# Neighbourhood attention in query tiles of 16 columns by 8 rows, with values and position bias laid out anew by DMA

## The chip, the core and the metric

The kernel runs on one core of a Trainium2 chip. A core has five engines, each with its own instruction stream that runs in order: TensorE (PE in the rows; its weight loads are shown apart, as PEld), VectorE (DVE), ScalarE (ACT), GpSimd (POOL) and SyncE (SP). They meet through semaphores. SP, ACT and POOL can also issue DMA transfers, which 16 DMA engines carry out. The metric is the device time of one execution in microseconds, as the median of several runs.

## What is computed

The reference is a chain of four mixer layers followed by a diffusion block, all in fp32, over 512 tokens of width 1024. The change touches the neighbourhood attention of that last block. The 512 tokens are a grid of 8 rows by 64 columns; there are 8 heads of width 64. A query attends, in one softmax, to the grid keys of its window (all 8 rows, 16 columns around its own, clamped at the edges), with a position bias, and to all 256 context keys.

```
col_start = clip(col - 8, 0, 48)                       # 16 columns per query column
col_in = (col[None] >= col_start[:, None]) & (col[None] < col_start[:, None] + 16)
s_loc = einsum('bqhd,bkhd->bhqk', q_r, k_b) * scale + bias    # bias = rpb[h, row diff, column diff]
s_loc = where(band_mask, s_loc, NEG_INF)
s_ctx = einsum('bqhd,bchd->bhqc', q_r, k_ctx) * scale
p = softmax(concatenate([s_loc, s_ctx], -1))
out = p[..., :band] @ v_b + p[..., band:] @ v_ctx
```

## The kernel before

The whole chain is one program. Stages are separated by `meet()`: each of PE, DVE, ACT and POOL drains, adds to one semaphore (`stage_over`) and waits until all four have done so. Weights come as 2 MB slots through a ring of two buffers, issued by SP. Activations stay in SBUF, token features on partitions (`hF`, `xF`) or tokens on partitions, depending on the stage.

Three places matter here.

**After the first convolution layer** (at about 210 us): PE multiplies by the output weights (`project_out("a_out0")`, two slots of four banks of 8 matmuls). DVE adds each bank to the residual (`add_residual`), ACT squares the sum (`norm("b")`, line 917), DVE adds the squares up (`add_square`), one PE matmul sums over partitions, ACT takes the root (line 919), and DVE scales the input of the next layer, for which PE waits.

**The input projections of the last block** (`project_many("d_q", ...)`, about 1513 to 1790 us): 38 groups of 8 matmuls; ACT takes each group out of PSUM (`take_many`, line 1128): first the queries `D_QF`, then keys `D_KF` (512 grid and 256 context keys), values `D_V` (6 tiles of 128 keys), then gates. `spatial()` follows with 8 matmuls and ends in a `meet()`. POOL has nothing to do meanwhile: it is at that same `meet()` from the end of `conv_parts("a_in1")` on.

**`neighbourhood()`**: 8 heads, each with 4 query tiles of 128 tokens (two grid rows of 64 columns). Per tile:
- PE `scores` (lines 645, 646): queries against all 512 grid keys, into one bank, and against the 256 context keys, into another.
- DVE `bias` (1752 to 1758): adds the bias to the 512 grid scores and takes their maximum in one instruction, takes the maximum of the context scores, joins both, scales by -0.125.
- ACT `exps` (1153, 1155): exponentials of both parts with their sums, into `D_P`.
- PE `turn` (654): six 128x128 transposes of `D_P`; ACT `move` (1162, 1163) copies them to `D_PT`.
- PE `values` (663): six matmuls of `D_PT` with `D_V`; DVE `finish` divides once per head.

PE runs two tiles ahead with the scores: turn of tile n, scores of n+2, values of n-1. POOL copies the queries and keys of each head to `D_QS` and `D_KS` (2091), loads the head's bias from HBM (`in_rpb`, 512 KB, line 2097), adds the column mask and multiplies by 8 (2101, 2104). It does this one head ahead; the first head's bias is made after the meeting that ends `spatial()`. In the trace each fp32 matmul of `scores` and `values` is two PE records; a transpose is one.

After it, `turn_branches` transposes the result back and ACT and DVE copy it to `hF`.

Of the kernel before, what the change touches and what calls it, by code (L numbers as in the profile page):

```python
# [63 lines left out]
def build(nc, wstream, cols_d, const_d, rows_d, pos_d, x_d, ctx_d, rpb_d, ws_d, out_d):  # L64
# [10 lines left out]
    with ExitStack() as ctx:  # L75
# [93 lines left out]
        def alone(eng):  # L169


            eng.sem_inc(passed, 1)
# [6 lines left out]

        def lat_dst(m, t):  # L180
            return C_LAT[:, t, 0:416] if m == 0 else C_LAT[:, t, 416:672]
# [74 lines left out]
        D_V = area(5120, 6, S)  # L256
# [6 lines left out]
        D_QS = area(20480, S)  # L263
        D_KS = area(21000, S + CTX)
        D_WS = area(30720, GROUPS, P)
        D_BIAS = area(25600, 2, 1024)
        D_P = area(27648, 2, S + CTX)
        D_PT = area(29184, 2, S + CTX)
        D_O = area(30720, NT, S)
        D_M = area(0, KT, S)  # L270
        na_st = small[:, 0:48].rearrange("p (u s t) -> p u s t", u=2, s=6)
# [62 lines left out]
        def _(pe):  # L334
# [287 lines left out]
            def spatial():  # L622
                ready, mixed = signal("vn_ready"), signal("gm_mixed")
                pe.wait_ge(signal("d_q_taken"), len(in_groups()))
                pe.wait_ge(signal("ws_in"), 16)
# [6 lines left out]
            def neighbourhood():  # L632

                copied, scored = signal("n_copied"), signal("n_scored")
# [3 lines left out]
                def scores(h, u, qt, start=False):  # L638
                    q, k = D_QS[64 * u:64 * u + 64, :], D_KS[64 * u:64 * u + 64, :]
                    if qt == 0:  # L640
                        pe.wait_ge(copied, 2 * h + 2)
                    if not start:
                        pe.wait_ge(weighed, 8 * h + 2 * qt - 3)
                    b = 2 * (qt % 2)
                    pe.matmul(bank[:, b, :], q[:, qt * P:(qt + 1) * P], k[:, 0:S], start=True, stop=True)
                    pe.matmul(bank[:, b + 1, 0:CTX], q[:, qt * P:(qt + 1) * P], k[:, S:S + CTX],
                              start=True, stop=True).then_inc(scored, 1)

                def turn(h, qt, start):
                    pe.wait_ge(weighed, 8 * h + 2 * qt + 2)  # L650
                    if not start:
                        pe.wait_ge(moved, 8 * h + 2 * qt)
                    for kt in range(6):
                        mm = pe.transpose(bank[:, 4 + kt // 4, (kt % 4) * P:(kt % 4 + 1) * P],
                                          D_P[:, qt % 2, kt * P:(kt + 1) * P], ident)
                    mm.then_inc(turned, 1)

                def values(h, u, qt, start):
                    pe.wait_ge(moved, 8 * h + 2 * qt + 2)
                    if qt == 0 and not start:  # L660
                        pe.wait_ge(taken, h - 1)
                    for kt in range(6):
                        mm = pe.matmul(bank[:, 6 + u, qt * 64:(qt + 1) * 64], D_PT[:, qt % 2, kt * P:(kt + 1) * P],
                                       D_V[:, kt, ds(h * 64, 64)], start=(kt == 0), stop=(kt == 5))
                    mm.then_inc(summed, 1)

                def body(h, u, first_head, opening, last):
                    for qt in range(NT):
                        turn(h, qt, first_head and qt == 0)
                        if qt < 2:  # L670
                            scores(h, u, qt + 2)
                        elif not last:
                            scores(h + 1, 1 - u, qt - 2)
                        if qt:
                            values(h, u, qt - 1, opening)
                        elif not first_head:
                            values(h - 1, 1 - u, NT - 1, False)

# [1639 lines left out]
```

## Time and profile before

| | |
|---|---|
| runs of before | 4001.94, 4004.82, 4045.99 us; median 4004.82 |
| profiled execution | 4024.9 us, span 4023.2 us |
| PE busy | 3653.6 us (91%) |
| DVE, ACT, POOL busy | 1555.2, 924.7, 643.3 us |
| granted TensorE clock, mean | 0.924 of full speed |
| neighbourhood stage | 1797 to 2027 us |

The page gives shares over the whole program. The stage is read from the timeline (start, duration, engine, line, operation, and in brackets the idle time before it and what ended it), from groups of instructions by line, and from tables of busy time by stretch with the granted clock.

### The profile page before, as it was taken

What the parts mean: (1) busy time and instruction counts of PE and PEld (TensorE: products, weight loads), DVE (VectorE), ACT (ScalarE), POOL (GpSimd) and SP (SyncE); (2) the same over time, 40 slices, a digit from 0 to 9 for tenths busy, and PEclk for the clock granted to TensorE, in tenths of its full rate; (3) what the DMA queues carried; (4) which work ended last, traced back from release to release, by engine and by line L of the source; (5) the groups of instructions that cost most, each with busy time, mean ns of one, the idle gap of its engine ahead of it and who ended that gap; (6) DMA issues with size and microseconds to landing.
All of it is one profiled execution on the core that took longest, in us unless ns stands there. A gap on an engine that the chain in (4) does not pass through costs nothing. (4 is left out here: it accounts for less than half of the span.)

```text
span 4023.2 us, 38545 instructions
## 1 busy us (share of the span) xinstructions
PE 3653.6 (91%) x14286; PEld 1996.4 (50%) x14286; DVE 1555.2 (39%) x2687; ACT 924.7 (23%) x1425; POOL 643.3 (16%) x388
## 2 busy tenths in 40 slices
PE   7999989889989999989999895665899999999998
PEld 6844447454455854446754442553344444444443
DVE  4223463316233220002221299997424424423522
ACT  1002025213341011113301231223223212312311
POOL 4600000000003610002101131663001001100100
PEclk9999978999999999995589998787899999999999
DMA  3212110143322221120011331335434334323422
GB/s 134 84 63 84 63 63 0 42 167 114 137 100 73 94 74 52 65 87 27 11 42 63 112 150 73 125 141 188 152 120 141 115 109 151 136 103 127 146 104 83
DMA packets 93926, 393.65 MB, mean 98 GB/s; under 512 B 3728, under 2 KB 69392, under 8 KB 71312
## 3 DMA queue, kind: packets, MB, share of 16 engines
q1 hardware_dynamic: 21744, 302.85, 20.5%
q10 hardware_dynamic: 70944, 85.46, 6.2%
q0 software_dynamic: 1152, 4.19, 0.3%
q8 instruction: 54, 0.88, 0.1%
q14 instruction: 32, 0.26, 0.0%
HBM read 348.45 MB, written 44.04 MB: 98 GB/s over the span
## 5 line engine op out<-in xcount | busy, mean ns | idle before, releaser
L742 PE MATMUL bank<-work 128*128 128x512 bf16 x2048 | 784.8, 383 | 63.8 <-DVE work L1926 38.6
L743 PE MATMUL bank<-work 128*128 128x512 bf16 x2048 | 784.8, 383 | 0.0
L744 PE MATMUL bank<-work 128*128 128x512 bf16 x2048 | 784.5, 383 | 0.0
L742 PEld LDWEIGHTS bank<-work 128*128 128x128 bf16 x2048 | 201.1, 98 | 323.8 <-issue 41.6
L1208 ACT ACTIVATE work<-ring 128x4096 bf16<-128x4096 f32 x65 | 234.9, 3615 | 517.3 <-PE bank L744 467.6
L617 PE MATMUL bank<-hF,ring 128*128 128x512 f32 x768 | 336.0, 600 | 12.4 <-ACT hF L928 11.6
L1915 DVE TENSOR_TENSOR work<-ring,work 128x4096 bf16<-128x4096 f32 x57 | 252.2, 4425 | 199.5 <-ACT work L1208 183.3
L744 PEld LDWEIGHTS bank<-work 128*128 128x128 bf16 x2048 | 202.2, 99 | 247.2 <-issue 9.8
L743 PEld LDWEIGHTS bank<-work 128*128 128x128 bf16 x2048 | 201.9, 99 | 239.9 <-issue 3.6
L1898 DVE TENSOR_TENSOR work<-const,work 128x2048 f32<-128x2048 f32 x64 | 246.8, 3931 | 3.6 <-ACTq L165 3.6
L728 PE MATMUL bank<-work 128*128 128x128 f32 x1024 | 157.2, 326 | 99.3 <-POOL work L2115 99.3
L617 PEld LDWEIGHTS bank<-hF,ring 128*128 128x128 f32 x768 | 147.7, 193 | 199.9 <-issue 195.7
L2147 POOL CAST work<-rs 128x512 f32 x96 | 77.8, 820 | 992.9 <-DVE rs L1951 992.9
L441 PE MATMUL bank<-ring,hF 128*128 128x512 f32 x512 | 221.9, 596 | 1.9 <-ACT work L1011 1.0
L382 PE MATMUL bank<-h_parts,w_parts 128*128 128x512 f32 x512 | 202.8, 396 | 15.5 <-ACT h_parts L937 15.5
L728 PEld LDWEIGHTS bank<-work 128*128 128x128 f32 x1024 | 151.2, 238 | 105.5 <-issue 90.3
L384 PE MATMUL bank<-h_parts,w_parts 128*128 128x512 f32 x512 | 202.4, 395 | 0.0
L2115 POOL TENSOR_TENSOR work<-work 128x2048 f32<-128x2048 f32 x32 | 175.4, 5482 | 139.3 <-DVE work L1898 139.3
L1965 DVE SCALAR_TENSOR_TENSOR xF<-bank,ada,xF 128x512 f32 x32 | 24.0, 750 | 401.0 <-PE bank L744 400.6
L2066 POOL COPY work<-work 128x256 f32 (+3 forms) x32 | 14.5, 453 | 930.3 <-DVEq L165 644.9
L2168 POOL TENSOR_TENSOR w_parts<-ring,w_parts 128x1024 fp32r<-128x1024 f32 x64 | 161.6, 2525 | 5.1
L441 PEld LDWEIGHTS bank<-ring,hF 128*128 128x128 f32 x512 | 97.7, 191 | 125.5 <-issue 125.5
(247 smaller groups left out, 4485.1 us busy)
## 6 DMA issues: line engine op xcount, KB each, us to landing
ring<-in_wstream SPq DMA_DIRECT2D x142, 2048.0 KB, 7.7
gates<-work ACTq DMA_DIRECT2D x16, 2048.0 KB, 6.3
work<-gates ACTq DMA_DIRECT2D x32, 1024.0 KB, 6.3
hidden<-hF ACTq DMA_DIRECT2D x8, 1024.0 KB, 3.9
hF<-hidden ACTq DMA_DIRECT2D x8, 1024.0 KB, 8.6
work<-in_rpb POOLq DMA_DIRECT2D x8, 512.0 KB, 3.8
xF<-in_x SPq DMA_DIRECT2D x1, 2048.0 KB, 7.5
out<-hF SPq DMA_DIRECT2D x4, 512.0 KB, 2.7
```

The source lines that it names most:

```text
L382: pe.matmul(out, w_parts[:, j % 2, 0, k, :], h_parts[:, 0, k, :], start=(k == 0), stop=False)
L384: pe.matmul(out, w_parts[:, j % 2, 1, k, :], h_parts[:, 0, k, :], start=False, stop=False)
L441: mm = pe.matmul(bank[:, 4 * p + t, :], hF[:, k, t * P:(t + 1) * P], w[:, k, :], start=(k == 0), stop=(k == KT - 1))
L617: mm = pe.matmul(bank[:, g % 8, 0:width], lhs, rhs, start=(k == 0), stop=(k == len(pairs) - 1))
L728: mm = pe.matmul(bank[:, 4 * (b % 2) + g, t * P:(t + 1) * P], G_B[:, b, 4 * g + t, :], G_A[:, b, 4 * g + t, :], start=True, stop=True)
L742: pe.matmul(out, a(0), b(0), start=(k == 0), stop=False)
L743: pe.matmul(out, a(0), b(1), start=False, stop=False)
L744: mm = pe.matmul(out, a(1), b(0), start=False, stop=(k == n - 1))
L1208: act.activation(parts[:, p, 0, :], ring[:, p, :], ACT.Copy).then_inc(signal("split_hi"), 1)
L1898: v.tensor_tensor(marks[:, b], cst("iota").rearrange("p (a r) -> p a r", a=1) .broadcast_to([P, GC, N_KEYS]), e.broadcast_to([P, GC, N_KEYS]),
L1915: v.tensor_tensor(SPLIT[:, p, 1, :], ring[:, p, :], SPLIT[:, p, 0, :], ALU.subtract)\
L2115: nc.gpsimd.tensor_tensor(G_A[:, b], G_A[:, b], gate_.broadcast_to([P, GC, N_KEYS]), ALU.mult).then_inc(first_hot, 1)
```

## The change

A query tile is now 16 grid columns by all 8 rows, instead of 64 columns by 2 rows. The windows of 16 neighbouring columns lie within 32 columns, so a tile meets 8 rows by 32 columns, 256 grid keys, and the 256 context keys: 512 in all, in one bank. So per tile there are two score matmuls of 256 columns, four transposes and four value matmuls. DVE's bias tile covers all 512 (zeros for the context), so one add-and-maximum serves both parts, and ACT has one exponential and one move per tile. `D_P`, `D_PT` and the banks are three deep instead of two; PE does scores of n+2, turn of n, values of n-2. POOL's copies of queries and keys are gone: queries are taken out of PSUM in the tile's order, and keys are read in place with a step.

What this needs is made by DMA:
- `arrange_bias` (ACT, between the first convolution layer and `norm("b")`): 192 transfers from HBM to HBM (3 column positions x 8 rows x 8 heads), each 16 rows of 8 pieces of 32 floats (128 bytes), to `rpb_tiles`.
- In POOL's part of `neighbourhood()`, at its start: one transfer of the values to HBM (`v_rows`), 24 small ones for the column masks, the first head's bias (3), then 32 of 32 partitions x 2 KB that bring the values back in the order of the tiles (`D_V`, 10 tiles of 128 keys). The bias of the first head is computed behind them in POOL's order.

```diff
@@ areas
-        D_V = area(5120, 6, S)
+        D_VR = area(5120, NT, S)
+        D_MASK = area(7168, 3, 32)
+        D_V = area(20480, 10, S)
+        D_BIAS = area(28672, 2, 3, S)
+        KEY_COL = [0, 8, 24, 32]
+        BIAS_OF = [0, 1, 1, 2]
@@ PE, neighbourhood
+                def scores(n):
+                    h, qt = n // NT, n % NT
+                    half = slice(64 * (h % 2), 64 * (h % 2) + 64)
+                    q = D_QF[half, h // 2, qt * P:(qt + 1) * P]
+                    near = D_KF[half, h // 2, 0:S].rearrange("p (r c) -> p r c", r=8)
+                    if n >= 3:
+                        pe.wait_ge(shifted, n - 2)
+                    pe.matmul(bank[:, n % 3, 0:256].rearrange("p (r c) -> p r c", r=8), q,
+                              near[:, :, KEY_COL[qt]:KEY_COL[qt] + 32], start=True, stop=True)
+                    pe.matmul(bank[:, n % 3, 256:512], q, D_KF[half, h // 2, S:S + CTX],
                               start=True, stop=True).then_inc(scored, 1)
...
+                    if n == 0:
+                        pe.wait_ge(signal("n_operands_in"), 57 * 16)
...
+                for n in range(last):
+                    if n + 2 < last:
+                        scores(n + 2)
+                    turn(n)
+                    if n >= 2:
+                        values(n - 2)
@@ ACT
+            def arrange_bias():
+                for v in range(3):
+                    qc, kc = (0, 16, 48)[v], (0, 8, 32)[v]
+                    for r in range(8):
+                        for h in range(NA_HEADS):
+                            near = rpb_d[h, qc:qc + 16, (7 - r) * 64:(15 - r) * 64].rearrange(
+                                "p (k c) -> p k c", c=64)[:, :, kc:kc + 32]
+                            act.dma_start(rpb_tiles[h, v, 16 * r:16 * r + 16, :].rearrange("p (k c) -> p k c", c=32),
+                                          near).then_inc(signal("n_rpb_arranged"), 16)
...
             conv_in("a_in0")
+            arrange_bias()
             norm("b")
@@ DVE, neighbourhood, per tile
-                    v.tensor_tensor_reduce(out=D_P[:, qt % 2, 0:S], in0=bank[:, b, :], ...
-                    order(v.reduce_max(st[:, 1, qt:qt + 1], bank[:, b + 1, 0:CTX], AX))
-                    order(v.tensor_tensor(st[:, 0, qt:qt + 1], st[:, 0, qt:qt + 1], st[:, 1, qt:qt + 1], ALU.max))
+                    order(v.tensor_tensor_reduce(out=D_P[:, n % 3, :], in0=bank[:, n % 3, :],
+                                                 in1=D_BIAS[:, h % 2, BIAS_OF[qt], :], scale=1.0, ...
@@ POOL, neighbourhood
+                pool.wait_ge(signal("d_q_taken"), 18)
+                pool.dma_start(v_rows.rearrange("(t p) n -> p t n", p=P), D_VR).then_inc(operands, 16)
+                for v in range(3):
+                    qc, kc = (0, 16, 48)[v], CONST["colmask"][0] + (0, 8, 32)[v]
+                    for r in range(8):
+                        pool.dma_start(D_MASK[16 * r:16 * r + 16, v, :], const_d[qc:qc + 16, kc:kc + 32])\
+                            .then_inc(operands, 16)
+                for u in range(2):
+                    g.memset(D_BIAS[:, u, :, 256:512], 0.0)
+                pool.wait_ge(signal("n_rpb_arranged"), 192 * 16)
+                load_bias(0)
+                pool.wait_ge(operands, 25 * 16)
+                rows_ = v_rows.rearrange("(r c) n -> r c n", r=8)
+                for qt in range(NT):
+                    for r in range(8):
+                        part = 32 * (r % 4)
+                        pool.dma_start(D_V[part:part + 32, 2 * qt + r // 4, :],
+                                       rows_[r, KEY_COL[qt]:KEY_COL[qt] + 32, :]).then_inc(operands, 16)
+                for h in range(NA_HEADS):
+                    pool.wait_ge(rpb_in, 3 * 16 * (h + 1))
+                    for v in range(3):
+                        b = D_BIAS[:, h % 2, v, 0:256].rearrange("p (k c) -> p k c", c=32)
+                        ins = g.tensor_tensor(b, b, D_MASK[:, v, :]...broadcast_to([P, 8, 32]), ALU.add)
+                    order(ins)
+                    g.tensor_scalar(D_BIAS[:, h % 2, :, 0:256], D_BIAS[:, h % 2, :, 0:256], 8.0, None, ALU.mult)\
+                        .then_inc(bias_made, 1)
+                    if h + 1 < NA_HEADS:
+                        if h >= 1:
+                            pool.wait_ge(shifted, NT * h)
+                        load_bias(h + 1)
```

The order of POOL's instructions where `neighbourhood()` begins. Before (2168 is the end of `conv_parts("a_in1")`; `stage_over` is the meeting's semaphore):

```order
L2168 TENSOR_TENSOR w_parts<-ring,w_parts 128x1024 [waits conv_w_rounded]
L2091 COPY work<-work 64x512 [waits conv_w_parts,stage_over]
L2091 COPY work<-work 64x768
L2097 DMA work<-in_rpb 128x1024 [waits n_copied]
L2101 TENSOR_TENSOR work<-work,const 128x1024 [waits n_rpb_in]
L2104 ISA [waits pool_own_order]
L2104 TENSOR_SCALAR work<-work 128x1024
```

The same place of POOL in the changed kernel:

```order
L2155 TENSOR_TENSOR w_parts<-ring,w_parts 128x1024 [waits conv_w_rounded]
L2063 DMA v_rows<-work 128x4x512 [waits conv_w_parts,stage_over,d_q_taken]
L2067 DMA work<-in_const 16x32 x24
L2070 MEMSET work 128x3x256 x2
L2060 DMA work<-rpb_tiles 128x256 [waits n_rpb_arranged]
L2060 DMA work<-rpb_tiles 128x256 x2
L2078 DMA work<-v_rows 32x512 [waits n_operands_in]
L2078 DMA work<-v_rows 32x512 x31
L2084 TENSOR_TENSOR work<-work 128x256 [waits n_rpb_in]
L2084 TENSOR_TENSOR work<-work 128x256 x2
L2087 ISA
L2087 TENSOR_SCALAR work<-work 128x3x256 [waits pool_own_order]
```

Where two copies and one transfer stood between the meeting and the first bias, there are now 60 transfers and two memsets; the first of them waits for the same meeting.

The order of ACT's instructions between the first convolution layer (950, 952) and the squares of `norm("b")` (917), in the changed kernel; before, line 917 followed line 954 directly:

```order
L952 ACTIVATE work<-bank 128x512 [waits conv_projected]
L954 REGISTER_ALU
L954 COMPARE_AND_BRANCH
L1158 DMA rpb_tiles<-in_rpb 128x1x32 [waits stage_over]
L1158 DMA rpb_tiles<-in_rpb 128x1x32 x191
L917 ACTIVATE work<-xF 128x512 [waits residual_added] x8
L919 ACT_TABLE_LOAD
```

The 192 transfers stand ahead of the eight squares, which ACT can't reach before it has issued them.

## Rows read from the trace of the kernel before

**Rows 1.** Part 1 of the page: busy us, share of the span, instructions.
```profile
PE 3653.6 (91%) x14286; PEld 1996.4 (50%) x14286; DVE 1555.2 (39%) x2687; ACT 924.7 (23%) x1425; POOL 643.3 (16%) x388
```

**Rows 2.** Neighbourhood stage by stretch: us; PE, PEld, DVE, ACT, POOL busy; PEclk, DMA, GB/s.
```profile
1797.00:1812.00 15.00, 4.67 (x8) 2.15 (x8) 2.75 (x10) 2.22 (x4) 7.96 (x7) 0.54 0.20 57
1812.00:2027.00 215.00, 214.33 (x696) 153.55 (x696) 48.01 (x174) 67.25 (x190) 47.69 (x32) 0.50 0.05 17
```

**Rows 3.** Timeline of PE over one tile of the steady state.
```profile
1837.42 1.49 PE L654 MATMUL bank<-const,work 128*128 128x128 f32 x6
1838.84 2.07 PE L645 MATMUL bank<-work 64*128 64x512 f32 x2
1840.71 1.06 PE L646 MATMUL bank<-work 64*128 64x256 f32 x2
1841.70 2.82 PE L663 MATMUL bank<-work 128*128 128x64 f32 x12
1844.31 1.49 PE L654 MATMUL bank<-const,work 128*128 128x128 f32 x6
```

**Rows 4.** Timeline of the stage's opening, and its last instruction.
```profile
1795.76 1.37 POOL L2091 COPY work<-work 64x512 f32<-64x512 f32 x2 [362.11 <-DVEq L165]
1805.29 2.77 POOL L2104 TENSOR_SCALAR work<-work 128x1024 f32<-128x1024 f32 x1 [0.28 <-POOL work L2101]
1812.38 1.54 PE L654 MATMUL bank<-const,work 128*128 128x128 f32 x6 [10.44 <-ACT work L1155]
2026.82 0.42 DVE L1739 TENSOR_TENSOR work<-bank,small 128x256 f32<-128x256 f32 x1 [9.54 <-PE bank L663]
```

**Rows 5.** Groups by line in the stage: busy us, mean ns | idle before, releaser.
```profile
L1155 ACT ACTIVATE work<-work,small 128x512 f32<-128x512 f32 x32 | 22.7, 710 | 0.0
L1752 DVE CUSTOM_DVE_ANT_0 work<-bank,work 128x512 f32<-128x512 f32 x32 | 22.1, 692 | 160.6 <-PE bank L646 148.0 <-POOL work L2104 12.6
L1162 ACT ACTIVATE work<-bank 128x512 f32<-128x512 f32 x32 | 19.1, 596 | 34.0 <-PE bank L654 34.0
L2101 POOL TENSOR_TENSOR work<-work,const 128x1024 f32<-128x1024 f32 x8 | 18.7, 2342 | 26.8 <-DMA work<-in_rpb 26.8
L2091 POOL COPY work<-work 64x512 f32 (+3 forms) x15 | 10.4, 719 | 83.0 <-PE bank L646 82.9
```

**Rows 6.** DMA issues on ACT and SP, one behind the other; issue ns, min/median/max.
```profile
1198.54 0.41 ACTq L1378 DMA_DIRECT2D work<-in_ctx  x1
1198.98 0.45 ACTq L1379 DMA_DIRECT2D work<-in_ws  x1
2.25 0.76 SPq L318 DMA_DIRECT2D rows<-in_rows  x1
3.05 0.45 SPq L318 DMA_DIRECT2D posi<-in_pos  x1
L1262 ACTq DMA_DIRECT2D gates<-work x16: 338/338/352, 2537.4 to 2773.7; - x16
L2097 POOL DMA_DIRECT2D work<-in_rpb x8: 612/614/747, 1797.8 to 1961.2; - x8
```

**Rows 7.** Timeline from the first convolution layer to the next norm's root.
```profile
210.37 16.15 PE L406 MATMUL bank<-work,ring 128*128 128x512 f32 x37 [1.67 <-DVEq L165]
265.68 0.69 DVE L1501 TENSOR_TENSOR xF<-xF,bank 128x512 f32<-128x512 f32 x1 [5.58 <-PE bank L406]
269.05 0.69 ACT L919 ACTIVATE rs<-bank,const 128x512 f32<-128x512 f32 x1 [0.71 <-PE bank L350]
```

**Rows 8.** DMA queues of the page: packets, MB, share of 16 engines' span (q10: ACT's).
```profile
q10 hardware_dynamic: 70944, 85.46, 6.2%
```

**Rows 9.** First attention stage (also 64-row scores, transposes, values) by stretch, columns as in rows 2.
```profile
580.00:620.00 40.00, 40.00 (x137) 27.73 (x136) 8.99 (x41) 15.78 (x43) 2.23 (x6) 0.50 0.00 1
620.00:631.00 11.00, 11.00 (x38) 7.63 (x39) 2.32 (x10) 4.16 (x13) 0.11 (x1) 0.51 0.00 0
631.00:690.00 59.00, 59.00 (x362) 42.00 (x361) 25.18 (x112) 39.30 (x110) 5.82 (x16) 1.00 0.00 0
```

More of the change, by code:

```diff
@@ new lines, in turn, with values @@
+                def turn(n):
+                    pe.wait_ge(weighed, n + 1)
+                    if n >= 3:
+                        pe.wait_ge(moved, n - 2)
+                    for kt in range(4):
+                        mm = pe.transpose(bank[:, 3 + n % 3, kt * P:(kt + 1) * P],
+                                          D_P[:, n % 3, kt * P:(kt + 1) * P], ident)
+                    mm.then_inc(turned, 1)
+                def values(n):
+                    h, qt = n // NT, n % NT
+                    pe.wait_ge(moved, n + 1)
+                    if n == 0:
+                        pe.wait_ge(signal("n_operands_in"), 57 * 16)
+                    if qt == 0 and h >= 2:
@@ L665, in values @@
                     mm.then_inc(summed, 1)
[L667 to L677, printed above, removed]
@@ L692, in neighbourhood @@
[L692 to L693 removed]
+                last = NT * NA_HEADS
+                scores(0)
+                scores(1)
+                for n in range(last):
[4 more added lines that the diff above has]
+                        values(n - 2)
+                values(last - 2)
+                values(last - 1)
                 meet()
@@ L1158, in move @@
-                def move(h, qt, start):
-                    act.wait_ge(turned, 4 * h + qt + 1)
-                    if not start:
-                        act.wait_ge(summed, 4 * h + qt - 1)
-                    act.activation(D_PT[:, qt % 2, 0:S], bank[:, 4, :], ACT.Copy).then_inc(moved, 1)
-                    act.activation(D_PT[:, qt % 2, S:S + CTX], bank[:, 5, 0:CTX], ACT.Copy).then_inc(moved, 1)
-                def body(h, u, first_head, opening, last):
-                    for qt in range(NT):
-                        move(h, qt, first_head and qt < 2)
-                        if qt < 2:
-                            exps(h, u, qt + 2)
-                        elif not last:
-                            exps(h + 1, 1 - u, qt - 2)
@@ L1187, in neighbourhood @@
+                last = NT * NA_HEADS
+                exps(0)
+                exps(1)
+                for n in range(last):
+                    move(n)
+                    if n + 2 < last:
+                        exps(n + 2)
                 meet()
@@ L1782, in neighbourhood @@
-                with dve.Fori(1, 3) as i:
-                    order.n = base + 20 * (i - 1)
-                    pair(i)
-                order.n = base + 40
-                pair(3, closing=True)
-                finish(7, 1)
+                for n in range(NT * NA_HEADS):
+                    if n >= 2 * NT and n % NT == 0:
+                        finish(n // NT - 2)
+                    bias(n)
+                finish(NA_HEADS - 2)
+                finish(NA_HEADS - 1)
                 meet()
```

198 lines of the change are left out of this document (63 added, 135 removed).

## The prediction

> **What bounds it now.** I began with the page's busy times: PE works 91% of the span [rows 1], so a change pays by what it takes off PE, and costs where it makes PE wait. Then the table by stretch: in the neighbourhood stage PE is busy 214.33 of 215 us at a granted clock of 0.50, the 1.2 GHz level, after an opening of 15 us in which it worked 4.67 us [rows 2]. DVE with 48, ACT with 67 and POOL with 48 us have room. So PE's own list of matmuls sets the stage, at half speed throughout. The timeline of one tile says what a tile costs: transposes from 1837.42 to 1838.84 (1.42 us for six), the 512-column scores to 1840.71 (1.87), the 256-column scores to 1841.70 (0.99), the values to 1844.31 (2.61 for six, 12 records) [rows 3]. That is 6.89 us a tile. The opening is another matter: POOL starts at 1795.76, when the meeting releases it, the first bias is ready at 1808.06 (1805.29 + 2.77), and PE's first transpose starts at 1812.38 after 10.44 us of idling [rows 4]. 32 transposes, 30 scores and 32 values by the prices above give 45.4 + 85.8 + 83.5 = 214.7 us; from 1812.38 to the last division at 2026.82 it took 214.4 [rows 4]. The prices hold.
>
> **The steady state.** Four transposes instead of six: 1.42 x 4/6 = 0.95 us. Two scores of 256 columns: 2 x 0.99 = 1.98. Four values instead of six: 2.61 x 4/6 = 1.74. A tile is 4.67 us, at the same clock. Nothing else comes near it: ACT has one exponential of 512 (0.71) and one move (0.60), DVE one add-and-maximum (0.69) and small work [rows 5]; with three buffers each of these is wanted two tiles after its input. POOL's bias for a head is three additions (a quarter of 2.34 each [rows 5]) and one scaling of 768 columns (three quarters of 2.77 [rows 4]), 3.8 us, and a transfer; it has some five tiles, over 20 us, to do it. After the first bias three scores are already done, so PE has 32 x 0.95 + 29 x 1.98 + 32 x 1.74 = 143.5 us, and about 1 us more for the last move: 144.5 instead of 214.4. The gain is 69.9 us. What the trace doesn't show is a matmul that reads its keys in runs of 32 with a step. Its bounds: no cost, or the price of the 512 columns it strides over, 0.88 us a tile, 28 us in all. I take no cost, since the same number of elements is read.
>
> **The opening.** The `wait` on the projected values in POOL's part looks as if the new transfers ran beside the projections, where POOL idles 362 us [rows 4]. The order of POOL's instructions shows that the first of them still waits for the meeting after `spatial()`. So all of it is added in front of the first bias, while PE, DVE and ACT wait. 60 transfers are issued in POOL's order. One issue took 0.61 us (0.75 once) [rows 6]; back to back none is shown. The nearest rows below are ACT's and SP's 0.44 to 0.47 from one start to the next, above it SP's 0.80 (2.25 to 3.05) [rows 6]; as an upper bound I take twice the POOL row, 1.3 us, a pause as long as the issue itself. I take 0.66, the row and a small gap: 39.6 us. Two memsets of 768 columns at about 1 us each (a copy of 512 or 768 takes 0.72 [rows 5]) and 4.1 us for the first bias make 45.7. The bias is ready at 1795.8 + 45.7 = 1841.5 instead of 1808.1. From there to the first transpose it took 4.3 us; without the context's maximum and second exponential I take 3.5. The stage then ends at 1841.5 + 3.5 + 144.5 = 1989.5 instead of 2026.8: 37.3 us earlier. With 0.45 us a transfer it is 49.9, with 1.3 it is 1.1 us later.
>
> **The move of the bias on ACT.** 192 transfers are issued ahead of `norm("b")`. Two that stand one behind the other on ACT start 0.44 us apart and the second takes 0.45 [rows 6], so 0.46 each and 88.3 us in all. ACT is free at about 210.4, when PE begins the output projection [rows 7], so it comes to the first square at 298.7. The projection hides only a part: its last residual is added at 265.68 and the root is taken at 269.05 [rows 7]. Behind the late ACT stands DVE: after two residuals it waits for the first square, so that six more additions to the residual and six of squares, 0.69 us each, are still to be done, 8.3 us, then a square, the sum over partitions and the root's table, some 4 us. The root moves to about 311.1, and PE, which waits for the scaled input, with it: 42.1 us lost. SP's weight stream doesn't depend on ACT here. By the smallest issue of ACT's rows, 0.34 us and a gap of 0.03 [rows 6], it is 25 us; by the 0.80 of SP it is 107. At about 0.18 us a transfer all would be hidden; no row is near it. The transfers need only land before POOL's wait some 1500 us later.
>
> These pieces are 128 bytes, and no row has a copy from HBM to HBM of that size. If the DMA engines were slower than ACT issues, ACT would be held back. The 24,576 pieces are 1536 per engine, so they keep up as long as one takes less than 88.3 us / 1536 = 57 ns. ACT's queue had 70944 packets of 1.2 KB on average in 6.2% of 16 engines' time, 56 ns each [rows 8]; a tenth of that size should be less, and I take no hold.
>
> The Trainium skill speaks against this: "DMA: Bandwidth & Descriptors", section Specifications, says that transfers under 512 B fall below line rate because the engine then reads, modifies and writes. By that rule each piece would pass twice; if that doubles the 56 ns, ACT would need 172 us instead of 88, and the sum below would come out 84 us higher. No run here shows which.
>
> The rest costs nothing that I can find: taking queries out in another order is the same number of elements on ACT, and `turn_branches` is copied back likewise.
>
> **The sum.** 42.1 - 37.3 = +4.8 us on the profiled execution's 4024.9, 4029.7. That execution lies 20 us above the median of the runs, 4004.8, which themselves spread over 44 us; on the median's scale it is 4009.6, and I predict 4010. A change of the stage by a third, eaten by its own preparations.
>
> **Rivals.**
> *The clock rises in the stage.* The first attention stage has a like mix of matmuls; it too came cold out of a wait, ran at 0.50 for 50 us, and then went to 1.00 at about 631 and stayed [rows 9]. In the neighbourhood stage before, that never came in 215 us [rows 2], and PE will now wait longer ahead of it. For it: a new rhythm of 4.67 us. In that first stage records per us rose from 137/40 to 362/59, so a tile would take 0.56 of 4.67, 2.6 us, still more than ACT's 1.3. Saved: 144.5 x 0.44 = 64 us, time 3946. Chance 0.14.
> *ACT is held back by the 128-byte pieces*, slower than before: place, the queue behind the 192 issues; it decides from 57 ns a piece on, and at 104 ns the kernel is 2% slower. At twice 56 ns it costs 172 - 88 = 84 us more: 4094. For it: no row with such pieces, HBM on both sides. Against it: the 56 ns are for pieces ten times as large, and the queue may take a backlog. Chance 0.16.
> *POOL's transfers are dearer*, 1.3 us each: 38 us more, 4048. Chance 0.12.
> *The tile doesn't shrink as said*, since the stepped keys are read at the price of 512 columns: 28 us more, 4038. Chance 0.05.
> *The issue on ACT hides after all*, so that only the stage's gain is left: 3968. Chance 0.05.
>
> **How the numbers follow.** The forecast itself keeps 0.48; its own range, from the ends of issue prices that are near the rows and the spread of the runs, is 3980 to 4050. To leave out no more than 2 in 10 the range reaches to the clock's case below and the held queue's above: 3940 to 4096. About 2%, 80 us, is what a measurement of this kernel tells from no change. Faster than 3925 needs the risen clock and cheap issues together: 0.06. Slower than 4085 needs the held queue, or dear transfers on both engines: 0.17. Within 2%: 0.77.
>
> **What would show it.** ACT's issues should stretch from 210 to about 299 with the first square behind them, and PE should idle some 45 us there. POOL should issue for 40 us after the meeting, PE idle as long, and then go from transpose to transpose in 4.7 us at 0.50. I'd be wrong if ACT's issues stand more than 0.6 us apart, if PE's clock is 1.00 in the stage, or if PE waits in it for ACT, DVE or a bias.

## The result

The changed kernel takes 4047.14 us (median of 20 runs, 4032.05 to 4085.19) where the kernel before, run beside it, takes 4008.32 (20 runs, 4001.94 to 4046.83). The ratio is 1.0076, 95% interval 1.0053 to 1.0098: a little slower, within the 2% and within the predicted range, but 37 us above the predicted 4010. The profiled execution of after took 4081.35 us, 34 more than its median; part of it is a stretch of low clock whose length varies from execution to execution (below), so I compare stages rather than totals.

Parts 1 and 3 of the profile's page of after, to set beside [rows 1] and [rows 8]:

```profile
PE 3595.2 (88%) x13966; PEld 1969.2 (48%) x14094; DVE 1535.7 (38%) x2615; ACT 899.3 (22%) x1329; POOL 664.2 (16%) x463
q10 hardware_dynamic: 98592, 88.62, 6.6%
```

PE is busy 58.4 us less, and the span is still longer: PE waits more. The first place is ACT's row of transfers. Its timeline (start, duration, engine, line, operation, idle time before and what ended it), and below it the group of its issues with the time to landing (both of after, against [rows 7] and [rows 6]):

```profile
210.29 127.51 ACTq L1158 DMA_DIRECT2D rpb_tiles<-in_rpb  x192
337.85 1.15 ACT L917 ACTIVATE work<-xF 128x512 f32<-128x512 f32 x2 [134.01 <-issue]
349.43 0.69 ACT L919 ACTIVATE rs<-bank,const 128x512 f32<-128x512 f32 x1 [1.66 <-PE bank L361]
```

```profile
L1158 ACTq DMA_DIRECT2D rpb_tiles<-in_rpb x192: 559/620/1144, 210.3 to 337.2; - x192
DMA to landing us min/median/max: 2.0/2.1/7.9
```

The issues go from 210.29 to 337.80, 0.664 us each, and a transfer lands 2.1 us after its issue in the median, 7.9 at most. The root stands at 349.43 instead of 269.05 [rows 7]: **80.4 us later**. PE's own wait there is 81.81 us.

The second place is POOL's opening and the stage. POOL's timeline in after, against [rows 4]:

```profile
1902.38 0.97 POOL L2063 DMA_DIRECT2D v_rows<-work  x1 [362.26 <-DVEq L165]
1903.35 11.52 POOL L2067 DMA_DIRECT2D work<-in_const  x24
1914.86 1.43 POOL L2070 MEMSET work<- 128x768 f32 x2
1916.21 1.66 POOL L2060 DMA_DIRECT2D work<-rpb_tiles  x3
1917.86 15.69 POOL L2078 DMA_DIRECT2D work<-v_rows  x32
1933.57 2.08 POOL L2084 TENSOR_TENSOR work<-work 128x256 f32<-128x256 f32 x3
1935.75 2.14 POOL L2087 TENSOR_SCALAR work<-work 128x768 f32<-128x768 f32 x1
```

and PE's, from its first transpose and over one tile, with DVE's last division (against [rows 3] and [rows 4]):

```profile
1941.15 1.12 PE L666 MATMUL bank<-const,work 128*128 128x128 f32 x4 [36.18 <-ACT work L1169]
...
1954.54 1.22 PE L656 MATMUL bank<-work 64*128 64x256 f32 x2
1955.55 1.06 PE L658 MATMUL bank<-work 64*128 64x256 f32 x2
1956.54 1.11 PE L666 MATMUL bank<-const,work 128*128 128x128 f32 x4
1957.45 1.81 PE L679 MATMUL bank<-work 128*128 128x64 f32 x8
1959.18 1.22 PE L656 MATMUL bank<-work 64*128 64x256 f32 x2
...
2081.40 0.42 DVE L1738 TENSOR_TENSOR work<-bank,small 128x256 f32<-128x256 f32 x1 [5.36 <-PE bank L679]
```

From POOL's start to the last division it takes 179.02 us (1902.38 to 2081.40) instead of 231.06 (1795.76 to 2026.82 [rows 4]): **52.0 us less**. The table by stretch (columns as in [rows 2]) shows PE as the limit of the steady part, as before, at the same half clock, and the idle opening ahead of it:

```profile
1897.00:1940.00 43.00, 6.68 (x29) 5.12 (x28) 5.41 (x15) 1.61 (x2) 37.08 (x69) 0.63 0.45 137
1942.00:2060.00 118.00, 118.00 (x405) 92.92 (x403) 25.24 (x90) 33.80 (x79) 38.99 (x46) 0.50 0.07 21
```

The third difference between the two profiled executions lies in a stage that the change doesn't touch. The first attention stage starts cold, and its clock comes back after some time: in before its first work is at 570.7 us and the clock is back at about 631 ([rows 9] shows it from 580 on), in after these are 648.6 and about 764:

```profile
660.00:680.00 20.00, 20.00 (x72) 14.43 (x72) 4.16 (x20) 7.86 (x22) 0.75 (x2) 0.50 0.00 0
760.00:765.00 5.00, 5.00 (x21) 3.70 (x20) 0.58 (x3) 2.27 (x5) 0.62 (x2) 0.57 0.00 0
765.00:770.00 5.00, 5.00 (x30) 3.53 (x30) 2.60 (x11) 2.94 (x9) 0.13 (x1) 1.00 0.00 0
```

Counted from the fall of the clock in the wait ahead of it, this stretch lasted 68 us in before and 123 in after, between 41 and 109 us in the traces of runs 1 to 4 below, and 27 us in those of runs 5 and 6. 55 us more at half speed are worth about half of that, 27 us. So the two profiled executions, 4024.9 and 4081.35, differ by 56.4 us, of which +80.4 are ACT's row, -52.0 the neighbourhood stage and +27 this stretch; about 1 us is left. The change itself is worth 80.4 - 52.0 = +28.4; the medians differ by 38.8.

### The profile page after: what moved, and what is told of

Its sections match the earlier page's. It is cut to its first block and busy times, and to the rows that moved or that the text cites. A ratio compares the mean times of both kernels' runs of the same rounds, so it can differ in the third digit from the quotient of the medians.

```text
span 4079.6 us, 37856 instructions
## 1 busy us (share of the span) xinstructions
PE 3595.2 (88%) x13966; PEld 1969.2 (48%) x14094; DVE 1535.7 (38%) x2615; ACT 899.3 (22%) x1329; POOL 664.2 (16%) x463
## 2 busy tenths in 40 slices
DMA packets 123657, 399.27 MB, mean 98 GB/s; under 512 B 32928, under 2 KB 98592, under 8 KB 101024
## 3 DMA queue, kind: packets, MB, share of 16 engines
q10 hardware_dynamic: 98592, 88.62, 6.6%
## 5 line engine op out<-in xcount | busy, mean ns | idle before, releaser
L742 PE MATMUL bank<-work 128*128 128x512 bf16 x2005 | 769.0, 384 | 38.6 <-DVE work L1902 24.1
L743 PE MATMUL bank<-work 128*128 128x512 bf16 x2004 | 768.7, 384 | 31.9 <-DVE work L1902 16.8
L744 PE MATMUL bank<-work 128*128 128x512 bf16 x2007 | 769.2, 383 | 2.5 <-issue 0.2
L628 PE MATMUL bank<-hF,ring 128*128 128x512 f32 x768 | 335.5, 600 | 12.4 <-ACT hF L928 11.6
```

Source lines behind the costliest of these rows:

```text
L628: mm = pe.matmul(bank[:, g % 8, 0:width], lhs, rhs, start=(k == 0), stop=(k == len(pairs) - 1))
L742: pe.matmul(out, a(0), b(0), start=(k == 0), stop=False)
L743: pe.matmul(out, a(0), b(1), start=False, stop=False)
L744: mm = pe.matmul(out, a(1), b(0), start=False, stop=(k == n - 1))
```

## The experiments

The first theory was: the two costs are separate, each can be taken away by itself, and the half clock of the stage is the stage's own, not a consequence of PE's idle opening. The rival for the clock was that the wait ahead of the stage makes it cold. Later runs ask what sets ACT's price, and what in the stage holds the clock.

**1. The row of transfers on POOL.** POOL issues the 192 transfers (`pool.dma_start` in `arrange_bias()`) after its last weight part of the first convolution layer, where it has nothing else to do; ACT issues none.

```diff
@@ ACT
-            arrange_bias()
@@ POOL
             conv_parts("a_in0")
+            arrange_bias()
```

> The changed kernel with one move: the 192 transfers of the bias are issued by POOL right after the first convolution layer, where POOL has nothing to do until the first attention, instead of by ACT ahead of norm b. Theory (the loss sits in ACT's 127 us of issues, of which the projection hides only a part): the root of norm b comes back from 349.4 to about 269 us and the kernel loses 80 us against the changed one, 4047 to about 3967, which is 1% below the kernel before. Rival (the 128-byte pieces themselves are slow on the DMA engines, or they slow the weight stream beside them): POOL's issues stretch beyond 0.66 us each, or PE waits for weights, and less than 50 us come back.

Measured: 3971.20 us (4 runs, 3966.87 to 3982.40); before, beside it, 4022.30 (19 runs); ratio 0.9866 (0.9830 to 0.9902). POOL took from 210.8 to 316.2 for them, 0.55 us each, PE waits for none of it, and the root is taken at 269.22, as in before. Against 4047 this is 76 us back, of the 80.4 that the trace shows; by the two ratios, each against the before beside it, it is 2.1% or 84 us. (The medians of before in this study lie between 4008 and 4023, so that a difference of two medians from different runs is good to some 15 us.) The term is confirmed, and so is that only its place on ACT costs.

**2. POOL's set-up ahead of the meeting.** The mask, the values and the first bias need the projections' end (`d_q_taken`), not the meeting after `spatial()`; so POOL does them, in a function `set_up()`, before it.

```diff
@@ POOL
             conv_parts("a_in1")
-            for _ in range(1):
-                meet()
+            set_up()
+            meet()
             neighbourhood()
```

> The changed kernel with POOL's preparation (values out and back, masks, first head's bias) ahead of the meeting that ends the spatial stage, behind its wait for the projected values. Theory 1 (PE's idle time at the opening costs its own length only, and the mix of matmuls keeps the clock at 0.50): the 36 us of idling go, tiles stay at 4.65 us, about 4011. Theory 2 (the idle time is also what brings the clock down): the clock stays at 1.00, tiles take about 2.6 us, and another 60 us go, about 3950. Rival to both: the preparation collides with the projections beside it (weights late, ACT or PE slowed) and gives part of it back.

Measured: 4013.20 us (10 runs, 3998.41 to 4025.18), ratio 0.9967 (0.9940 to 0.9993) to the same 4022.30; 34 us less than after (44 by the ratios). POOL's and PE's timelines of this kernel:

```profile
1700.08 0.97 POOL L2071 DMA_DIRECT2D v_rows<-work  x1 [193.70 <-ACT work L1131]
1733.36 2.14 POOL L2064 TENSOR_SCALAR work<-work 128x768 f32<-128x768 f32 x1
1868.88 1.68 POOL L2054 DMA_DIRECT2D work<-rpb_tiles  x3 [133.39 <-DVEq L165]
```

```profile
1873.07 0.66 PE L666 MATMUL bank<-const,work 128*128 128x128 f32 x4 [1.58 <-ACT work L1169]
```

The set-up is done at 1735.5 and POOL then idles 133.39 us to the meeting; PE waits 1.58 us where it waited 36.18. The first transpose still takes 0.66 us, the price at the full clock, but a few us later the clock falls and stays at 0.50: the wait cost its own length and nothing of the clock.

**3. Both.** The two edits together.

> Both moves together: POOL issues the bias transfers early, and POOL's preparation stands ahead of the meeting. If the two losses are separate, the gains add: 4047 - 80 - 36 = about 3931 with the stage at 0.50, about 3870 if the clock stays at 1.00.

Measured: 3933.05 us (5 runs, 3921.75 to 3980.32), ratio 0.9760 (0.9723 to 0.9798). The two gains add up: 76 + 34 = 110 from 4047 gives 3937. With its preparations hidden, the new tiling is worth 2.4%. PE's timeline, and the stretch that follows:

```profile
1837.72 0.59 PE L658 MATMUL bank<-work 64*128 64x256 f32 x2
1839.89 0.66 PE L666 MATMUL bank<-const,work 128*128 128x128 f32 x4 [1.58 <-ACT work L1158]
1840.48 0.70 PE L656 MATMUL bank<-work 64*128 64x256 f32 x2
1841.02 0.70 PE L658 MATMUL bank<-work 64*128 64x256 f32 x2
1841.64 1.11 PE L666 MATMUL bank<-const,work 128*128 128x128 f32 x4
1842.69 1.22 PE L656 MATMUL bank<-work 64*128 64x256 f32 x2
```

```profile
1842.00:1980.00 138.00, 138.00 (x488) 111.06 (x486) 28.15 (x102) 38.80 (x89) 37.88 (x44) 0.50 0.06 18
```

The same four transposes take 0.66 us at 1839.89 and 1.11 at 1841.64. PE has come warm into the stage, hardly waits, and is busy for all of the following 138 us, at half speed.

**4. The old tiling with an early opening.** The kernel before, with the first two heads' copies and bias ahead of the meeting, to see whether its 10 us of waiting [rows 4] made its stage cold.

```diff
             conv_parts("a_in1")
-            for _ in range(1):
-                meet()
+            neighbourhood(opening=True)
+            meet()
             neighbourhood()
```

> The kernel before, with one move: POOL's copies and bias of the first two heads stand ahead of the meeting that ends the spatial stage, so that PE doesn't idle 10 us in the opening. Theory 1 (the mix of matmuls sets the clock): only the 11 us go, about 3997, and the tiles stay at 6.89 us. Theory 2 (the idle time brings the clock down and the mix can hold it but not raise it): the stage runs at 1.00, tiles take about 3.8 us, and another 94 us go, about 3903.

Measured: 4000.18 us (10 runs, 3989.51 to 4037.57), ratio 0.9952 (0.9921 to 0.9983). The wait ahead of the first transpose shrinks from 10.44 to 3.11 us, and from the meeting to the last division the stage is 10 us shorter; the median is 22 us lower, of which the interval allows 7 to 32. The clock falls at about 1798 and stays at 0.50 for 218 us, so nothing was won beyond the wait. It falls within the 3.11 us that are left of the wait, though, so for the old tiling this run alone doesn't rule out the idle opening; run 8 does.

**5. What ACT's price depends on: whole rows.** Each of ACT's 192 transfers copies 16 rows of 1 KB instead of 16 x 8 pieces of 128 bytes; it takes the wrong columns of the bias.

```diff
-                            near = rpb_d[h, qc:qc + 16, (7 - r) * 64:(15 - r) * 64].rearrange(
-                                "p (k c) -> p k c", c=64)[:, :, kc:kc + 32]
+                            near = rpb_d[h, qc:qc + 16, (7 - r) * 64:(11 - r) * 64]
```

> The changed kernel with only the pieces altered: each of ACT's 192 transfers copies 16 whole rows of 1 KB in place of 16 x 8 pieces of 128 bytes (same bytes, same 192 instructions; it takes the wrong columns of the position bias, so the bias part of the scores is not the reference's). Theory P, the 0.66 us that ACT paid for an issue comes from the 128 pieces that each describes: the pitch falls to the 0.44 to 0.47 us of the plain loads, the 192 take 84 to 90 us, and the root after them stands at about 309 to 315 us in place of 349: the time falls by about 37 to 40 us against the changed kernel, to about 4008. Theory Q, it is a price per instruction of a transfer between two places of main memory in such a row: pitch 0.66, root at 349, time about 4047.

Measured: 4031.02 us (8 runs, 4028.35 to 4056.17), ratio 1.0026 (0.9985 to 1.0067) to a before of 4018.95. ACT's timeline:

```profile
210.30 125.17 ACTq L1157 DMA_DIRECT2D rpb_tiles<-in_rpb  x192
335.51 1.15 ACT L917 ACTIVATE work<-xF 128x512 f32<-128x512 f32 x2 [131.66 <-issue]
```

0.652 us each instead of 0.664: the number of pieces is worth 0.012 us an issue. What stands in the median beyond these 2.3 us lies within what executions of one kernel differ by.

**6. What it depends on: the two ends.** Four rows of 64 transfers on ACT: main memory to main memory in one stretch; on-chip to main memory; main memory to main memory in 128 pieces; main memory to on-chip. The bias is wrong data.

```diff
+                        act.dma_start(rpb_tiles[h, 0, 16 * r:16 * r + 16, :],
+                                      rpb_d[h, 2 * r:2 * r + 4, :].rearrange("a (b n) -> (a b) n", n=256)).then_inc(done, 16)
...
+                        act.dma_start(rpb_tiles[h, 1, 16 * r:16 * r + 16, :],
+                                      const[16 * r:16 * r + 16, 0:256]).then_inc(done, 16)
...
+                        act.dma_start(probe[16 * r:16 * r + 16, 12 * h:12 * h + 12],
+                                      rpb_d[h, 16 * r % 64:16 * r % 64 + 16, 0:12]).then_inc(done, 16)
```

> The changed kernel, with ACT's transfers in four rows of 64, one form each: main memory to main memory as one 16 KB stretch; on-chip memory to main memory, 16 rows of 1 KB; main memory to main memory in 128 pieces of 128 bytes, as in the change; main memory to on-chip memory, 16 rows of 48 bytes. The position bias is filled with wrong data, so the bias part of the scores is not the reference's; only ACT's pitch of issue is read. Theory S (the price goes with the two ends: main memory at both): pitch 0.65 in the first and third row, 0.38 to 0.47 in the second and fourth. Theory R (the price goes with issues in a long row, whatever they copy): 0.65 in all four. Theory C (the price goes with what is described, little for one contiguous stretch): the first clearly under 0.65, the third 0.65.

One execution, 4060.83 us, of which only ACT's timeline is read:

```profile
210.21 42.44 ACTq L1156 DMA_DIRECT2D rpb_tiles<-in_rpb  x64
252.68 31.31 ACTq L1160 DMA_DIRECT2D rpb_tiles<-const  x64
284.02 41.77 ACTq L1166 DMA_DIRECT2D rpb_tiles<-in_rpb  x64
325.82 30.26 ACTq L1170 DMA_DIRECT2D probe<-in_rpb  x64
```

Divided by 64: 0.663, 0.489, 0.653, 0.473 us. Theory S holds: with main memory at both ends an issue costs ACT 0.65 to 0.66 us, whether it is one stretch or 128 pieces; with one end on the chip 0.47 to 0.49 (0.02 above what the theory allowed), close to the 0.44 to 0.46 that the prediction took from [rows 6], whose rows all have one end on the chip. This is ACT's price: POOL issued the same transfers at 0.55 us (run 1), as much as it paid for its loads of 128 rows into the chip's memory (1.66 us for three). Why ACT pays more with main memory at both ends is open.

**7. Full rows in the scores.** In every run so far the stage was cold, busy and PE-bound. One property of its score products stands in the rows: `64*128 64x256`, a contraction over 64 of the array's 128 rows. Here the odd heads' queries stand in a second area, each area is zero in the half that belongs to the other head, and the products contract over all 128 rows. The results are the same, and so are the instructions; POOL makes the areas while it waits for the meeting.

```diff
-                    half = slice(64 * (h % 2), 64 * (h % 2) + 64)
-                    q = D_QF[half, h // 2, qt * P:(qt + 1) * P]
-                    near = D_KF[half, h // 2, 0:S].rearrange("p (r c) -> p r c", r=8)
+                    q = (D_Q2 if h % 2 else D_QF)[:, h // 2, qt * P:(qt + 1) * P]
+                    near = D_KF[:, h // 2, 0:S].rearrange("p (r c) -> p r c", r=8)
...
+                order(g.memset(D_Q2[0:64], 0.0))
+                order(g.tensor_copy(D_Q2[64:128], D_QF[64:128]))
+                order(g.memset(D_QF[64:128], 0.0))
```

> Built on the kernel with both repairs (3933 us). The score products of the neighbourhood stage contract over 64 rows, since a head is 64 deep; here the odd heads' queries stand in a second area, the other 64 rows are zero in both, and every score product contracts over all 128 rows, with the same results and the same instructions. POOL makes the second area in the wait ahead of the meeting that was idle for 133 us, so nothing else moves. Theory A, the half-empty rows of the scores are what keeps the granted clock at 0.50 through this stage: the clock returns to 1.00 within the stage, and of the about 143 us at 0.50 up to half is saved, less what ACT and DVE then bound: about 3870 us, with a tile of about 2.5 to 3 us. Theory B, the clock falls for what all the rest of a tile shares (many short products and transposes): clock 0.50 for all the stage, tile 4.65 us, 3933 us within 1%.

Measured: 3859.13 us (4 runs, 3847.32 to 3861.70), ratio 0.9587 (0.9529 to 0.9645) to a before of 4018.95. One tile of PE's timeline and the stretch:

```profile
1802.58 0.65 PE L656 MATMUL bank<-work 128*128 128x256 f32 x2
1803.06 0.59 PE L658 MATMUL bank<-work 128*128 128x256 f32 x2
1803.49 0.60 PE L666 MATMUL bank<-const,work 128*128 128x128 f32 x4
1803.93 1.00 PE L679 MATMUL bank<-work 128*128 128x64 f32 x8
1804.77 0.65 PE L656 MATMUL bank<-work 128*128 128x256 f32 x2
```

```profile
1802.00:1860.00 58.00, 57.80 (x431) 54.00 (x430) 24.70 (x91) 34.14 (x77) 32.17 (x37) 1.00 0.13 35
```

The clock never falls. A tile takes 2.19 us (1802.58 to 1804.77) instead of 4.65, and PE is still the limit. Twice the rows, the same columns: a little less than half the time.

**8. Full rows in the old tiling.** The kernel before, with padded copies for the two head parities.

```diff
-                    q, k = D_QS[64 * u:64 * u + 64, :], D_KS[64 * u:64 * u + 64, :]
+                    q, k = (D_QS2, D_KS2) if u else (D_QS, D_KS)
...
+            for pad in (D_QS[64:128], D_KS[64:128], D_QS2[0:64], D_KS2[0:64]):
+                order(nc.gpsimd.memset(pad, 0.0))
             meet()
             neighbourhood()
```

> The kernel before, with its score products contracting over all 128 rows: each head parity has its own copy areas, whose other 64 rows POOL zeroes once ahead of the meeting; same results, same instructions otherwise, the old tiling of 512 keys. Theory A (half-empty rows of the score products hold the clock at 0.50), as it came out on the changed kernel: the clock returns to 1.00 here too, the tile falls from 6.89 us to about half, 3.4 to 3.5, the steady part from 214 to about 110, and the time from 4019 to about 3915; then the change is worth some 55 us less than these figures suggest at equal clock, and the kernel with both repairs and full rows (3859) keeps a lead of about 1.4%. Theory A2, the full rows help only beside 256-key tiles (two score products of 256 columns for a tile instead of 512 + 256): clock 0.50 and 4019 us within 1%.

Measured: 3896.50 us (6 runs, 3892.49 to 3922.77), ratio 0.9691 (0.9649 to 0.9732) to a before of 4021.57. Here PE does wait at the opening, 9.60 us, starts at half speed, and recovers. Its first transposes, and the stretches on either side:

```profile
1820.90 1.54 PE L656 MATMUL bank<-const,work 128*128 128x128 f32 x6 [9.60 <-ACT work L1157]
```

```profile
1806.00:1824.00 18.00, 7.62 (x17) 4.21 (x18) 2.75 (x10) 4.58 (x11) 10.02 (x8) 0.64 0.24 83
1828.00:1920.00 92.00, 91.14 (x615) 75.99 (x615) 47.05 (x162) 57.31 (x170) 42.69 (x30) 1.00 0.11 35
```

So an idle opening makes the first microseconds of this stage cold, and the form of the scores decides whether it gets warm again; with that the rival on the idle opening falls in the old tiling too. A tile of the old tiling takes 3.24 us here. This edit alone brings more than the change with both repairs (0.9760), and run 7 keeps a lead of about 1% over it. An early opening as in run 4, worth 22 us there, was not tried with it.

**9. Full rows in the changed kernel, nothing else.** The edit of run 7, with the change's two costs left in place.

> The changed kernel as it is (ACT's row of transfers and POOL's opening after the meeting left in place), with only the score products of the neighbourhood stage over all 128 rows. Measured with the other tiling (before with full rows): 3896 us. Theory 1, the two costs of the change stay whole while its saving shrinks with the clock (tile 2.19 against 3.24 us, 32 tiles, 34 us less; +80 for ACT's transfers, some +30 for the opening): 3896 - 34 + 110 = about 3970, some 2% slower than the old tiling at the same clock. Theory 2, the opening is partly hidden or the stage's first tiles are slower, so that it comes out even: 3896 within 1%.

Measured: 3974.97 us (4 runs, 3973.50 to 3999.29), ratio 0.9897 (0.9824 to 0.9970) to a before of 4023.10. PE waits 36.17 us ahead of its first transpose at 1907.80, as in after, starts at 0.50, and this time the clock is back within 5 us:

```profile
1914.00:1980.00 66.00, 65.36 (x488) 61.12 (x488) 27.63 (x98) 38.19 (x87) 33.80 (x40) 1.00 0.13 37
```

Run 8 against its own before is 0.9691: with the scores at the full clock, the change as written makes the kernel about 2% slower, as theory 1 said. Its costs are waits, which don't shrink with the clock; its saving is PE work, which does.

**10. Full rows in the first attention stage too.** The kernel of run 7; POOL zeroes the unused 64 rows of `qF` and `kF` at that stage's opening.

```diff
-                    pe.matmul(bank[:, qt % 2, 0:n], a.qF[0:a.dim, u, qt * P:(qt + 1) * P],
-                              a.kF[0:a.dim, u, 0:n], start=True, stop=True).then_inc(scored, 1)
+                    pe.matmul(bank[:, qt % 2, 0:n], a.qF[0:P if a.dim == 64 else a.dim, u, qt * P:(qt + 1) * P],
+                              a.kF[0:P if a.dim == 64 else a.dim, u, 0:n], start=True, stop=True).then_inc(scored, 1)
```

> The kernel with both repairs and full rows (3859), with the 64-deep score products of the first attention stage over all 128 rows as well (POOL zeroes the unused 64 rows of the two transposed areas at the stage's opening, some 4 us; same results). Theory A (half-empty rows of the score products hold the clock down wherever they stand): the stage's stretch at 0.50, 41 to 123 us long in the traces so far, is gone or down to the opening; half of it is saved, 20 to 60 us less 4, about 3825. Theory B (in this stage the clock comes back by itself, and its first stretch at 0.50 has another cause): stretch as before, 3859 within 1%.

Measured: 3832.42 us (4 runs, 3823.39 to 3851.01), ratio 0.9518 (0.9454 to 0.9582). The stage by stretch:

```profile
587.60:595.00 7.40, 6.63 (x24) 4.68 (x25) 1.04 (x6) 4.53 (x9) 2.17 (x6) 0.50 0.00 0
595.00:690.00 95.00, 93.15 (x654) 75.16 (x654) 45.05 (x200) 72.08 (x200) 8.96 (x24) 1.00 0.00 1
```

Cold for 7 us of its work, instead of the 60 of before and the 115 of after. Counted from the fall of the clock it is 17 us, and with 64 rows it was 27 to 123 us (27 in runs 5 and 6, which the expectation overlooked). One trace of this kernel against a stretch that varies so much is weak evidence, and 3832 against 3859 is too: the intervals of the two ratios overlap.

The clock is also only part of the gain. From its first work to its last values the stage took 136.6 us in run 7 and 112.1 here, of which 32 and 8 us were cold; half of that difference is 12 us, half of what was gained. The rest is that the same stage runs faster at the same granted clock of 1.00. From one head's 256-column scores to the next head's, in run 7 (64 rows) and here (128):

```profile
659.67 0.70 PE L506 MATMUL bank<-work 64*128 64x256 f32 x2
667.20 0.70 PE L506 MATMUL bank<-work 64*128 64x256 f32 x2
```

```profile
604.01 0.65 PE L506 MATMUL bank<-work 128*128 128x256 f32 x2
610.68 0.65 PE L506 MATMUL bank<-work 128*128 128x256 f32 x2
```

A head takes 7.53 us with 64 rows and 6.67 with 128; what in the products makes the difference was not examined. This is the fastest kernel of the study, 4.8% below before.

## Why the prediction came out as it did

That the change would come out within 2%, and the range, were right; the number was 37 us too low, and two terms of the sum were off in opposite directions. That the time still lay in the range is in part luck: 15 of the 38 us by which ACT's row was dearer came back from the stage, the forecast's own range ended at 4050, 3 us above what was measured, and the wider one had been set for a risen clock and a held queue, neither of which came.

**ACT's row of transfers: the term that was mis-sized.** The prediction took 0.46 us an issue and so 88.3 us; it was 0.664 and 127.5 us. All else of this step held: issue from 210.4, nothing lands late, and the root follows the first square by 11.6 us (337.85 to 349.43), against 12.4 predicted. With 0.664 in the prediction's own sum the root is at 210.4 + 127.5 + 12.4 = 350.3, 1 us from what was measured. The mistake was in the choice of the row: "two that stand one behind the other on ACT" load from main memory into the chip's memory, while the 192 go from main memory to main memory, and run 6 shows that this, and not their number or their pieces, is worth 0.16 to 0.19 us an issue. The text set 0.6 us as the mark from which it would be wrong, so by its own sign this step failed; the upper end was 0.80, and the real price lay between. That no row had a copy between two places of main memory the prediction noted for the pieces, but not for the price of an issue.

**The 128-byte pieces did not hold ACT back.** The rival at 4094 stood on it. Landings at 2.1 us behind each issue show no backlog. By the page, ACT's queue went from 70944 packets at 6.2% of 16 engines' span [rows 8] to 98592 at 6.6%: 6.6% of 4079.6 x 16 less 6.2% of 4023.2 x 16 is some 320 us over 27648 packets, about 12 ns each (9 to 14, as the shares are rounded), far below the 57 ns at which the rival began. The rule of the Trainium skill ("DMA: Bandwidth & Descriptors", section Specifications) that transfers under 512 B pay for a read and a modification speaks of what an engine pays inside, which no run here shows; what run 5 shows is next to no difference in pitch (0.652 and 0.664 us) or landing (2.0 and 2.1 us) between pieces of 1 KB and of 128 bytes.

**The opening was over-priced.** 60 transfers of POOL took 0.97 + 11.52 + 1.66 + 15.69 = 29.8 us, 0.50 each where the prediction took 0.66: it added a small gap to an issue of 0.61, but back to back these smaller ones go faster than that row. From the meeting to the first bias it was 35.5 us instead of 45.7. The structure was right: the set-up stood behind the meeting, though none of it needed to (run 2). The rival of 1.3 us a transfer fell.

**The tile was right,** 4.65 us against 4.67, at 0.50, PE the limit, nothing waited for; the stepped keys cost nothing, and that rival fell as well. The first transpose followed the bias by 3.3 us (3.5 predicted). The steady part took 140.25 us instead of 144.5. The tile's 0.02 us make 0.6 of that. The rest is the stage's end: the last scores start at 2071.72, some 7 us later the clock rises, and the last 24 records of values take 2.79 us where 8 had taken 1.81. That fits what run 7 shows.

The sum with measured terms is +80.4 - 52.0 = +28.4 where it was +42.1 - 37.3 = +4.8: 38 us too little on ACT, 15 too much on the stage. The medians' 38.8 leaves 10 us more. The stretch of low clock in the first attention stage lasted 27 to 123 us in the executions profiled with 64 rows there, and could account for it; that the change itself lengthens that stretch was not shown.

**The clock.** That the rise would not come, the prediction's main line, was right. Its reason was missing: the first attention stage, with "a like mix", did recover, and the text could say neither why there nor why not here, and gave the rise 0.14. The runs show what holds it in the neighbourhood stage: runs 7, 8 and 9 change the rows over which the scores contract, and beside that only POOL's zeros and copies, in two tilings; in each the granted clock stays at 1.00, or comes back to it within 5 us of the first transpose. PE's being busy alone doesn't bring it back (138.00 of 138 us at 0.50), and the opening's wait doesn't decide it: with 64 rows the clock falls after a wait of 1.58 us (runs 2 and 3), with 128 it comes back after 9.60 and 36.17 (runs 8 and 9). Run 10 points the same way in the first attention stage, but less surely. Left open is why that stage gets warm by itself after 27 to 123 us, though its scores too contract over 64 rows: 64 rows alone don't hold the clock everywhere.

## What to carry to other kernels

Price an issue by a row with the same engine and the same two ends, and look which engine idles at that place before putting a row of transfers on one. When a stage is bound by TensorE, look at the granted clock first: where it is 0.50 with TensorE busy, try the products' form (here, 64-deep contractions padded with zeros to 128 rows) before rearranging the work, since that edit halved the steady part of the old tiling (6.89 to 3.24 us a tile) and the rearrangement took a third off it. And what a change saves on the engine shrinks when the clock doubles, while the waits that it adds stay.

## What the hardware showed that was not expected

- In the neighbourhood stage score products over 64 rows kept the granted clock at 0.50 (1.2 GHz) for 138 to 218 us of nearly unbroken work; the same products over 128 rows, half of them zeros, ran at 1.00 (2.4 GHz) in the same place, 2.19 instead of 4.65 us a tile.
- In the first attention stage, at a granted clock of 1.00 in both cases, a head took 7.53 us with scores over 64 rows and 6.67 with 128.
- A back-to-back issue on ACT cost 0.65 to 0.66 us with main memory at both ends, whether the transfer had 1 or 128 pieces, and 0.47 to 0.49 with one end on the chip.
- POOL's back-to-back issues cost 0.48 us for 16 partitions, 0.49 for 32 and 0.55 for 128, and 0.55 with main memory at both ends, less than the 0.61 of the single larger loads [rows 6].
